# A two-layer sequence encoder on eight cores: second norm woven into the output projection, final norm woven into the last MLP, one set of sums moved to GpSimd

## The chip, the cores and the metric

The kernel runs on all 8 cores of one Trainium2 chip. Each core computes one element of the batch, so the cores run the same program on different data and exchange nothing. The metric is device time in microseconds (us) of the slowest core.

## What is computed

x is 2048 tokens by 1024 channels, in float32. Two layers, each with a token mixer and an MLP, and a norm at the end:

```python
for l in range(2):
    sh1, sc1, g1, sh2, sc2, g2 = split(silu(c) @ ada_w[l] + ada_b[l], 6)
    h = rmsnorm(x, norm1_g[l]) * (1 + sc1) + sh1
    ya, yb, yc, yd = pool(h), ssm(h), rglru(h), gmlp(h)      # 4 branches, 512 wide
    proj   = einsum('blkw,kwd->blkd', [ya, yb, yc, yd], w_branch[l])
    gates  = sigmoid(h @ w_gate[l] + b_gate[l])
    merged = sum over k of gates_k * proj_k
    x = x + g1 * (merged @ w_out[l])
    h2 = rmsnorm(x, norm2_g[l]) * (1 + sc2) + sh2
    x = x + g2 * (square(relu(h2 @ w_ff1[l])) @ w_ff2[l])    # 4096 wide
return rmsnorm(x, final_g)
```

## The kernel before

Every tensor lies channels by tokens: x is 8 chunks of 128 channels by 2048 tokens (`B.xT`), and tokens come in 4 token tiles of 512 (called tt). SBUF is one array named arena with hand-planned addresses, PSUM has 8 banks of 128x512 (ps). There is no scheduler: each engine has a program of its own, run in the order in which it is written, and engines wait for each other by counting semaphores (`Flag.mark` counts, `P.wait_ge` waits). `join` is a barrier of all five engines. SP issues plain DMAs, GpSimd (POOL) issues those that cast float32 weights to bf16.

**Merge (`pe_merge`, `dve_merge`, `act_merge`).** 128 tiles t per layer. A tile is one branch k = t//32 (in the order A, D, B, C), one chunk of 128 output channels (t//4 % 8) and one token tile (t%4). TensorE computes the gate (8 matmuls, L835) and the branch's projection (4 matmuls, L851); ScalarE turns the gate into tanh (L1206); VectorE multiplies (L1704 for the first branch, L1708 for the others) and adds the product into the accumulator `macc`: for the second branch (tiles 32 to 63) with L1712, for the third with L1715, for the fourth with L1719, which writes the merged bf16 rows `mrg`. The products of the later branches lie in two buffers, `mtmp`, used in turn. Between the tiles the RG-LRU branch is computed: its side matmuls on TensorE (L819, L823), long element-wise steps and scans over 1024 or 2048 tokens on VectorE (L1775, L1782, L1787, L1804, L1809, L1816), its activations on ScalarE (L1253, L1268, L1282 to L1291). In layer 0, 40 side pieces also compute the conditioning vector c @ ada_w: each takes four loads of 256 KB (L1953, tensor adaw) into four buffers, which are loaded again only after the piece before has been used, and runs as L805. From tile 86 to 124 such a piece comes every second tile.

**Output projection (L884, L1843).** 32 tiles of 8 matmuls: the outer loop runs over the 8 chunks of output channels, the inner over the 4 token tiles. `wob` holds two blocks of w_out; a block is loaded (L2040) when the block two before it has been used. VectorE adds the result to the saved x (L1843), which SP has read back in 8 transfers of 1 MB, one chunk of channels each.

**Second norm and MLP.** After the projection comes `join("merge")`, and then the second norm of token tiles 0 and 1: ScalarE squares 8x512 elements (L960), TensorE sums over channels with 8 matmuls (L541), ScalarE takes Ln and Exp (L967, L969), VectorE scales (L1386, 8 per token tile) and ScalarE shifts and writes h2 (L975, 8 per token tile). The MLP runs in four parts p of 32 tiles g (L917, first matrix, 8 matmuls each) and 16 tiles o (L930, second matrix, 16 matmuls each); p = 0, 1 belong to token tiles 0 and 1, p = 2, 3 to token tiles 2 and 3. ScalarE squares (L1339), VectorE applies the relu (L1895) and adds the second matrix's result to x (L1909). Weights come by GpSimd's queue (L2050, L2055). In layer 0 the next layer's parameters are computed beside the MLP.

**Final norm (L943, L953, L1361 to L1373, L1923, L1930).** After `join("mlp")`, for each token tile in turn: ScalarE squares (L1361), TensorE sums (L943), ScalarE takes Ln and Exp (L1365, L1367), VectorE scales 8 chunks (L1923), TensorE transposes 32 blocks of 128x128 in float32 (L953), ScalarE and VectorE copy them to two token buffers (L1373, L1930), SP writes them out (L2298).

## Time and profile before

| | us |
|---|---|
| median of 3 runs | 3141.96 |
| lowest, highest | 2934.88, 3181.74 |
| the profiled execution | 2939.01 |
| its span (slowest core, core 4) | 2937.1 |
| spans of the eight cores | 2906.3 to 2937.1 |
| granted TensorE clock of the cores, mean | 0.926 to 0.931 |

The span runs from the first to the last instruction of the slowest core; 1.9 us of the profiled execution lie around it. The eight cores are within 31 us of each other. All times below are of core 4, in us from the span's start. The names after the line numbers are tensors (`arena` is all of SBUF, `ps` is PSUM); PE is TensorE, PEld its weight loads, DVE VectorE, ACT ScalarE, POOL GpSimd, SPq and POOLq the DMA-issuing queues.

### The profile page before, as it was taken

Reading aid. Unit: us, or ns where it says so; the run is one execution under the profiler, and the core shown is the slowest. Engines: PE = TensorE matmul, PEld = TensorE weight load, DVE = VectorE, ACT = ScalarE, POOL = GpSimd, SP = SyncE. Lnnn points to the kernel's source line nnn. Section 1 sums busy time; section 2 is a strip of 40 time slices with the busy share of each in tenths; the row PEclk is TensorE's granted clock in tenths of the full one; section 3 lists DMA queues with packets and bytes.
Section 4 is the critical chain, followed back from the end, with each engine's and each line's share of the span. In section 5 each row is a group of like instructions: output and inputs, shape, how many; then the busy total and the mean of one; then the engine's idle time right before and its main releaser. Section 6 shows DMA issues by size and latency. Waiting matters only on the chain.

```text
span 2937.1 us, 36195 instructions; the slowest of 8 cores (2906.3 to 2937.1 us)
## 1 busy us (share of the span) xinstructions
PE 2510.1 (85%) x11853; PEld 1140.6 (39%) x11853; DVE 1591.3 (54%) x2064; ACT 1211.3 (41%) x1674; POOL 337.7 (11%) x551
## 2 busy tenths in 40 slices
PE   4458878999989969989995888898989979999983
PEld 2223453333333424434442444343434424444442
DVE  5377667577744446656553465757765432333323
ACT  4666553666611042343226455466662040421203
POOL 1152010222223000000000001000000000000000
PEclk8678879999999979999997889999999989999986
DMA  9555562445455435554747744232223434334422
GB/s 256 178 140 136 151 165 60 125 115 138 119 172 162 138 62 102 103 100 70 134 98 177 165 132 103 58 68 35 61 41 83 120 57 87 58 72 70 81 44 107
DMA packets 173478, 318.84 MB, mean 109 GB/s; under 512 B 43816, under 2 KB 95856, under 8 KB 167152
## 3 DMA queue, kind: packets, MB, share of 16 engines
q0 software_dynamic: 62720, 159.68, 28.7%
q1 hardware_dynamic: 108272, 152.65, 17.4%
q10 hardware_dynamic: 2304, 4.20, 0.4%
q8 instruction: 101, 1.65, 0.2%
q14 instruction: 81, 0.66, 0.1%
HBM read 359.08 MB, written 70.35 MB: 146 GB/s over the span
## 4 chain that ended last, share of the span: by engine, by line
PE 67%; DVE 11%; ACT 8%; DMA 7%; issue 6%; SPq 0%; DVEq 0%; POOL 0%; ACTq 0%; POOLq 0%
PE ps L917 15%; PE ps L930 14%; PE ps L835 12%; PE ps L851 5%; PE ps L819 4%; PE ps L884 3%; DMA arena<-x 2%; PE ps L805 2%; PE ps L680 2%; DVE arena L1386 2%; PE ps L684 2%; ACT arena L975 1%; DVE arena L1679 1%; DMA arena<-adaw 1%; PE ps L594 1%
## 5 line engine op out<-in xcount | busy, mean ns | idle before, releaser
L835 PE MATMUL ps<-arena 128*128 128x512 bf16 x2048 | 494.9, 385 | 4.4 <-DMA arena<-wbr 4.4
L917 PE MATMUL ps<-arena 128*128 128x512 bf16 x2048 | 457.9, 385 | 26.9 <-ACT arena L975 16.9
L930 PE MATMUL ps<-arena 128*128 128x512 bf16 x2048 | 450.7, 381 | 14.4 <-DVE arena L1909 14.4
L1339 ACT ACTIVATE arena<-ps 128x512 f32<-128x512 f32 x256 | 152.7, 598 | 421.5 <-PE ps L917 381.9
L1206 ACT ACTIVATE arena<-ps,arena 128x512 f32<-128x512 f32 x256 | 175.0, 688 | 340.2 <-PE ps L835 338.1
L917 PEld LDWEIGHTS ps<-arena 128*128 128x128 bf16 x2048 | 200.9, 98 | 278.8 <-issue 46.4
L835 PEld LDWEIGHTS ps<-arena 128*128 128x128 bf16 x2048 | 198.7, 98 | 268.8 <-issue 42.0
L930 PEld LDWEIGHTS ps<-arena 128*128 128x128 bf16 x2048 | 199.6, 98 | 260.8 <-issue 23.6
L1895 DVE SCALAR_TENSOR_TENSOR arena<-ps,arena 128x512 bf16<-128x512 f32 x256 | 176.7, 691 | 208.7 <-ACT arena L1339 201.1
L851 PE MATMUL ps<-arena 128*128 128x512 bf16 x1024 | 265.1, 381 | 0.0
L1708 DVE SCALAR_TENSOR_TENSOR arena<-arena,ps 128x512 f32<-128x512 f32 x192 | 131.6, 685 | 243.8 <-PE ps L851 206.4
L1909 DVE SCALAR_TENSOR_TENSOR arena<-ps,arena 128x512 f32<-128x512 f32 x128 | 96.0, 752 | 270.0 <-PE ps L930 269.8
L851 PEld LDWEIGHTS ps<-arena 128*128 128x128 bf16 x1024 | 99.0, 98 | 132.2 <-issue 16.3
L1386 DVE SCALAR_TENSOR_TENSOR arena<-arena 128x512 f32<-128x512 f32 x128 | 90.7, 750 | 103.5 <-ACT arena L969 55.3
L819 PE MATMUL ps<-arena 128*128 128x512 bf16 x512 | 120.9, 378 | 2.1 <-DVE arena L1732 1.2
L884 PE MATMUL ps<-arena 128*128 128x512 bf16 x512 | 111.5, 378 | 3.4 <-DMA arena<-wout 2.3
L1953 POOL DMA_DIRECT2D arena<-adaw x160 | 85.9, 552 | 218.1 <-PE ps L805 182.3
L1942 POOL DMA_DIRECT2D arena<-wgate x64 | 34.7, 543 | 660.0 <-PE ps L851 660.0
L1704 DVE SCALAR_TENSOR_TENSOR arena<-arena,ps 128x512 f32<-128x512 f32 x64 | 44.4, 694 | 116.8 <-PE ps L851 95.6
L960 ACT ACTIVATE arena<-arena 128x4096 bf16<-128x4096 f32 x16 | 57.9, 3618 | 119.2 <-SPq L495 61.3
L1253 ACT ACTIVATE arena<-ps,arena 128x512 f32<-128x512 f32 x128 | 86.3, 686 | 49.8 <-DVE arena L1804 37.6
L594 PE MATMUL ps<-arena 128*128 128x512 bf16 x256 | 70.0, 439 | 36.4 <-ACT arena L982 25.6
(223 smaller groups left out, 3321.3 us busy)
## 6 DMA issues: line engine op xcount, KB each, us to landing
arena<-adaw POOLq DMA_DIRECT2D x160, 256.0 KB, 4.3
arena<-wff POOLq DMA_DIRECT2D x32, 1024.0 KB, 10.7
arena<-wff POOLq DMA_DIRECT2D x64, 512.0 KB, 7.3
xscr<-arena SPq DMA_DIRECT2D x8, 2048.0 KB, 17.2
arena<-angscr SPq DMA_DIRECT2D x128, 128.0 KB, 5.2
arena<-wgate POOLq DMA_DIRECT2D x64, 256.0 KB, 3.9
arena<-xscr SPq DMA_DIRECT2D x16, 1024.0 KB, 6.7
arena<-win POOLq DMA_DIRECT2D x8, 1024.0 KB, 18.3
```

What stands on the lines that cost most here:

```text
L594: mm = P.e.matmul(banks[2 + i % 3], lhsT=B.wss[l][:, kc, j * 128:(j + 1) * 128], rhs=B.hT[:, kc, tt * 512:(tt + 1) * 512], start=kc == 0, ...
L819: mm = pe.matmul(bank, lhsT=B.wlr[part][:, kc, :], rhs=B.hT[:, kc, tt * 512:(tt + 1) * 512], start=kc == 0, stop=kc == 7)
L835: mm = pe.matmul(gate_bank(t), lhsT=B.wgb[w % 2][:, kc, :], rhs=B.hT[:, kc, tt * 512:(tt + 1) * 512], start=kc == 0, stop=kc == 7)
L851: mm = pe.matmul(proj_bank(t), lhsT=B.wbb[w % 2][:, kc, :], rhs=rhs[:, tt * 512:(tt + 1) * 512], start=kc == 0, stop=kc == 3)
L884: mm = pe.matmul(banks[(4, 5, 2, 0)[i % 4]], lhsT=B.wob[do % 2][:, kc, :], rhs=B.mrg[kc][:, tt * 512:(tt + 1) * 512], start=kc == 0, stop= ...
L917: mm = pe.matmul(banks[2 + g % 3], lhsT=B.w1b[fi % 2][:, kc, fc % 4 * 128:(fc % 4 + 1) * 128], rhs=B.h2[:, kc, t2 * 512:(t2 + 1) * 512], s ...
L930: mm = pe.matmul(banks[5 + o % 2], lhsT=B.w2b[di % 3][:, fc, :], rhs=B.f1[:, fc, t2 * 512:(t2 + 1) * 512], start=fc == 0, stop=fc == 15)
L1206: P.e.activation(out=B.sgt[t % 3], in_=gate_bank(t), func=AF.Tanh, bias=B.pcol[l][:, R_BG + k * 8 + dch:R_BG + k * 8 + dch + 1], scale=0.5 ...
L1339: act.activation(out=B.fsq[g % 2], in_=banks[2 + g % 3], func=AF.Square).then_inc(f_act.sem, f_act.mark(l, g))
L1386: dve.scalar_tensor_tensor(out=R.tmp[c % 2], in0=B.xT[:, c, sl], scalar=B.modA[l][:, a:a + 1], in1=R.rt[tt % len(R.rt)], op0=ALU.mult, op1 ...
L1708: dve.scalar_tensor_tensor(out=B.mtmp[b], in0=B.sgt[t % 3], scalar=1.0, in1=proj_bank(t), op0=ALU.add, op1=ALU.mult).then_inc(m_prod.sem, ...
L1895: dve.scalar_tensor_tensor(out=B.f1[:, fc, t2 * 512:(t2 + 1) * 512], in0=banks[2 + g % 3], scalar=0.0, in1=B.fsq[g % 2], op0=ALU.is_gt, op ...
```

## The change

Three parts; line numbers move by them, so lines of the changed kernel are given only beside its own rows.

1. **Output projection by token tile, second norm inside it.** The outer loop runs over token tiles, the inner over output chunks. All eight blocks of w_out have a place of their own; TensorE waits for the first six together, then for the last two. x is read back in pieces of four chunks by one token tile (again 1 MB each, in runs of 2 KB in place of 8 KB). The norm of token tiles 0 and 1 is issued within the projection's tiles, and the join after it is gone. The first two blocks of w_ff1 are loaded once the last gate is done.

```diff
-            for do in range(8):
-                P.wait_ge(wo_in[do % 2], l, do)
-                for tt in range(4):
-                    i = do * 4 + tt
+            for tt in range(4):
+                for do in range(8):
+                    i = tt * 8 + do
+                    P.wait_ge(wo_in[do // 6], l, 5 if do < 6 else 7)
...
                     mm.then_inc(m_mm.sem, m_mm.mark(l, "out", i))
+                    if tt in (1, 2) and do == 3:
+                        P.wait_ge(m_sig, l, 126)
+                        pe_rms(P, l, 1, tt - 1, B.m_rms)
...
-                join(P, "pe", ("merge", l))
-                pe_rms(P, l, 1, 0, B.f_rms)
-                pe_rms(P, l, 1, 1, B.f_rms)
...
-                join(P, "act", ("merge", l))
-                act_rms_sq(P, l, 1, 0, B.f_rms)
...
+                P.wait_ge(m_x, l, 7)
+                P.wait_ge(mod_add, l, "h")
+                act_rms_sq(P, l, 1, 0, B.m_rms)
+                act_rms_rt(P, l, 1, 0, B.m_rms)
+                act_rms_h(P, l, 1, 0, B.m_rms, B.h2, half, range(3))
+                P.wait_ge(m_x, l, 15)
+                act_rms_sq(P, l, 1, 1, B.m_rms)
+                act_rms_h(P, l, 1, 0, B.m_rms, B.h2, half, range(3, 8))
+                act_rms_rt(P, l, 1, 1, B.m_rms)
+                act_rms_h(P, l, 1, 1, B.m_rms, B.h2, half)
...
+                    if 13 <= i < 21 or 21 <= i < 29:
+                        dve_rms_part(P, l, 1, (i - 13) // 8, B.m_rms, (i - 13) % 8)
```

GpSimd's program at the end of the merge. In layer 0 the six w_out blocks now come ahead of the loads of the last two conditioning pieces (pieces 38 and 39, used in tiles 122 and 124):

```diff
-                if l == 0:
-                    for i in range(MOD_TILES.index(120) + 1, 40):
-                        late_mod_weights(P, i)
+                P.wait_ge(u_dve, l, "ycst", 3)
+                P.wait_ge(z_mm, l, side_no[l]["zg", 3, 0, 3])
                 for do in range(8):
...
+                    if l == 0 and do == 6:
+                        for i in range(MOD_TILES.index(120) + 1, 40):
+                            late_mod_weights(P, i)
+                        P.wait_ge(z_mm, 0, side_no[0]["mod", 0, 0, 39])
```

GpSimd before, from the loads for the merge's last four tiles of layer 0 on (wgate and wbr are the gate's and the projection's weights):

```order
L1942 DMA arena<-wgate 128x1024
L1943 DMA arena<-wbr 128x512
L1953 DMA arena<-adaw 128x512 x8
L2040 DMA arena<-wout 128x1024 x8
L2072 IOTA arena 128x256
```

GpSimd in the changed kernel, at the same place:

```order
L2030 DMA arena<-wgate 128x1024
L2031 DMA arena<-wbr 128x512
L2135 DMA arena<-wout 128x1024 x6
L2046 DMA arena<-adaw 128x512 x8
L2135 DMA arena<-wout 128x1024 x2
L2150 DMA arena<-wff 128x4096 x2
L2179 IOTA arena 128x256
```

Six of the eight wout transfers have moved ahead of the last eight adaw transfers, and two of the MLP's weight transfers ahead of the iota.

2. **Second branch's sums on GpSimd, with a count of their own.** VectorE keeps the product (L1708); the sum L1712 goes to GpSimd, which issues it in its loop over the tiles, behind the loads of the same tile. A product waits for the sum two tiles before it, since there are two `mtmp` buffers; the third branch waits for the new count.

```diff
-            if t >= 34:
+            if 34 <= t < 66:
+                P.wait_ge(m_psum, l, t - 2)
+            elif t >= 66:
...
+                    if 32 <= t < 64:
+                        pool_sum(P, l, t)
...
+        def pool_sum(P, l, t):
+            sl = slice(t % 4 * 512, (t % 4 + 1) * 512)
+            P.wait_ge(m_prod, l, t)
+            P.e.tensor_tensor(out=B.macc[:, t // 4 % 8, sl], in0=B.macc[:, t // 4 % 8, sl], in1=B.mtmp[t % 2], op=ALU.add).then_inc(m_psum.sem, m_psum.mark(l, t))
```

3. **Final norm inside the last MLP.** Part p = 3 of layer 1 runs its 16 tiles token tile first (all eight blocks of w_ff2 have a place). The squares of a token tile are four activations of two chunks each. The sum over channels is now 32 matmuls with one column each (the squares as weights, a column of ones moving), which puts it on the partitions by token; Ln and Exp then run on 4 columns. TensorE transposes x itself, a piece being 4 transposes into one bank, 32 pieces in all; VectorE scales a piece by the token's factor and by final_g, read from DRAM as rows (`B.fgb`), and writes it to one of four token buffers. The scaling of 8 chunks (L1923) and ScalarE's copies (L1373) are gone, and so is `join("mlp")` in layer 1. TensorE has the sum of token tile 0 at g = 72, of 1 at g = 82, of 2 after o = 56; pieces 0 to 15 after o = 32 to 47, one each; pieces 16 to 27 after o = 57 to 62, two each; 28 and 29, the sum of token tile 3, then 30 and 31 at the end.

```diff
+        def pe_last_sum(P, tt):
+            P.wait_ge(o_act, "sq", tt, 3)
...
+            for n4 in range(4):
+                n = tt * 4 + n4
+                for c in range(8):
+                    mm = P.e.matmul(banks[0][:, n:n + 1], lhsT=B.osq[:, c, n4 * 128:(n4 + 1) * 128], rhs=B.onesb[:, 0:1], start=c == 0, stop=c == 7)
...
+            for c4 in range(4):
+                c = cg * 4 + c4
+                P.wait_ge(f_dve, DEPTH - 1, "x", x_final(n // 4, c))
+                tr = P.e.transpose(out=last_bank(i)[:, c4 * 128:(c4 + 1) * 128], in_=B.xT[:, c, n * 128:(n + 1) * 128], identity=B.ident)
...
+            P.e.scalar_tensor_tensor(out=B.otok[n % 4][:, sl], in0=last_bank(i), scalar=B.ort[:, n:n + 1], in1=B.fgb[:, sl], op0=ALU.mult, op1=ALU.mult).then_inc(o_tok.sem, o_tok.mark(i))
```

VectorE before, at the end of the program (each group of 8 scalings and 4 copies comes four times):

```order
L1895 SCALAR_TENSOR_TENSOR arena<-ps,arena 128x512 x32
L1909 SCALAR_TENSOR_TENSOR arena<-ps,arena 128x512 x16
L1923 SCALAR_TENSOR_TENSOR arena<-arena 128x512 x8
L1930 COPY arena<-ps 128x512 x4
L1923 SCALAR_TENSOR_TENSOR arena<-arena 128x512 x8
```

VectorE in the changed kernel, at the end of its program (L2005 is the MLP's addition to x, L617 the final scaling of a piece; ps1 to ps7 are the banks they read):

```order
L2005 SCALAR_TENSOR_TENSOR arena<-ps6,arena 128x512
L617 SCALAR_TENSOR_TENSOR arena<-ps4,arena 128x512
L617 SCALAR_TENSOR_TENSOR arena<-ps1,arena 128x512
L2005 SCALAR_TENSOR_TENSOR arena<-ps5,arena 128x512
L617 SCALAR_TENSOR_TENSOR arena<-ps7,arena 128x512
L617 SCALAR_TENSOR_TENSOR arena<-ps2,arena 128x512
L2005 SCALAR_TENSOR_TENSOR arena<-ps6,arena 128x512
L2005 SCALAR_TENSOR_TENSOR arena<-ps5,arena 128x512
L2005 SCALAR_TENSOR_TENSOR arena<-ps6,arena 128x512
L617 SCALAR_TENSOR_TENSOR arena<-ps3,arena 128x512
L617 SCALAR_TENSOR_TENSOR arena<-ps4,arena 128x512
L617 SCALAR_TENSOR_TENSOR arena<-ps1,arena 128x512
```

Only the last 8 of 32 scalings (three of them shown) stand behind the last addition to x; the others have moved between the MLP's additions.

## Rows read from the trace of the kernel before

**Rows 1.** The page's first part: busy time, share of the span, instructions.

```profile
span 2937.1 us, 36195 instructions; the slowest of 8 cores (2906.3 to 2937.1 us)
...
PE 2510.1 (85%) x11853; PEld 1140.6 (39%) x11853; DVE 1591.3 (54%) x2064; ACT 1211.3 (41%) x1674; POOL 337.7 (11%) x551
```

**Rows 2.** Chain that ended last, by time: start, us, engine, line, count.

```profile
1014.81 20.89 PE ps L884 x96
1036.80 3.63 ACT arena L960
...
1065.25 9.71 PE ps L917 x32
...
2321.65 34.75 PE ps L884 x160
...
2386.43 56.21 PE ps L917 x248
...
2497.89 55.25 PE ps L917 x256
...
2787.42 55.27 PE ps L930 x256
```

**Rows 3.** Timeline at layer 0's projection end: start, us, engine, line, operation, idle before.

```profile
1034.07 0.75 DVE L1843 SCALAR_TENSOR_TENSOR arena<-ps,arena 128x512 f32<-128x512 f32 x1 [0.97 <-PE ps L884]
...
1046.48 3.61 ACT L960 ACTIVATE arena<-arena 128x4096 bf16<-128x4096 f32 x1
...
1054.15 1.42 DVE L1386 SCALAR_TENSOR_TENSOR arena<-arena 128x512 f32<-128x512 f32 x2 [0.26 <-ACT arena L975]
```

**Rows 4.** Timeline of the end: last addition to x, last copy.

```profile
2842.85 0.75 DVE L1909 SCALAR_TENSOR_TENSOR arena<-ps,arena 128x512 f32<-128x512 f32 x1 [2.70 <-PE ps L930]
...
2933.39 0.69 DVE L1930 COPY arena<-ps 128x512 f32<-128x512 f32 x1 [0.54 <-DMA out<-arena]
```

**Rows 5.** Busy times over 32 transposes: stretch, us, PE PEld DVE ACT POOL, PEclk.

```profile
2880.30:2885.40 5.10, 4.99 (x32) 4.78 (x32) 1.39 (x2) 1.20 (x2) 0.00 (x0) 0.73 0.25 102
```

**Rows 6.** TensorE's timeline over 24 narrow matmuls in layer 0's MLP.

```profile
1493.12 0.17 PE L581 MATMUL ps<-arena 128*128 128x16 bf16 x1
...
1493.93 1.89 PE L930 MATMUL ps<-arena 128*128 128x512 bf16 x8
```

**Rows 7.** A wait of TensorE, 1992 to 2094 us: total, times, longest.

```profile
PE ps L823 <- ACT arena L1253: 11.0, 2, 5.5
```

**Rows 8.** VectorE's timeline before the second of these waits.

```profile
2074.04 2.29 DVE L1787 TENSOR_TENSOR arena<-arena 128x2048 f32<-128x2048 f32 x1 [1.30 <-ACT arena L1291]
...
2077.03 0.69 DVE L1712 TENSOR_TENSOR arena<-arena 128x512 f32<-128x512 f32 x1
2077.64 2.29 DVE L1804 TENSOR_TENSOR_SCAN arena<-arena 128x1024 f32<-128x1024 f32 x1
```

**Rows 9.** Lines L1712 (layer 0, layer 1) and L2068: min/median/max ns, starts.

```profile
L1712 DVE TENSOR_TENSOR arena<-arena x32: 693/694/695, 590.6 to 711.5; 128x512 f32<-128x512 f32 x32
L1712 DVE TENSOR_TENSOR arena<-arena x30: 693/694/695, 1981.4 to 2093.3; 128x512 f32<-128x512 f32 x30
L2068 POOL TENSOR_SCALAR arena<-arena x64: 547/703/2567, 35.4 to 235.0; 128x256 f32<-128x256 f32 x64
```

**Rows 10.** Timeline, layer 0: conditioning pieces and their loads, then w_ff1's.

```profile
861.01 3.88 PE L805 MATMUL ps<-arena 128*32 128x512 f32 x8 [6.79 <-DMA arena<-adaw]
...
949.18 0.55 POOL L1943 DMA_DIRECT2D arena<-wbr  x1
951.89 2.15 POOL L1953 DMA_DIRECT2D arena<-adaw  x4 [2.16 <-PE ps L805]
956.54 2.61 PE L805 MATMUL ps<-arena 128*32 128x512 f32 x8
...
1039.32 1.08 POOL L2050 DMA_DIRECT2D arena<-wff  x2 [0.61 <-issue]
```

**Rows 11.** Busy times of a stretch; last: PEclk, DMA share, GB/s.

```profile
1055.00:1059.00 4.00, 2.47 (x7) 0.96 (x8) 1.72 (x3) 2.89 (x5) 0.00 (x0) 0.74 0.05 10
```

More of the change, by code:

```diff
@@ new lines, in act_last_sq, with act_last_rt @@
+        def act_last_sq(P, tt, k):
+            if tt > 0:
+                P.wait_ge(o_pe, "sum", tt - 1)
+            for c in (2 * k, 2 * k + 1):
+                P.wait_ge(f_dve, DEPTH - 1, "x", x_final(tt, c))
+            P.e.activation(out=B.osq[:, 2 * k:2 * k + 2, :], in_=B.xT[:, 2 * k:2 * k + 2, tt * 512:(tt + 1) * 512], func=AF.Square).then_inc(o_act.sem, o_act.mark("sq", tt, k))
+        def act_last_rt(P, tt):
+            rt = B.ort[:, tt * 4:tt * 4 + 4]
+            P.wait_ge(o_pe, "sum", tt)
+            P.e.activation(out=rt, in_=banks[0][:, tt * 4:tt * 4 + 4], func=AF.Ln, bias=B.epsc[:, 0:1], scale=1.0 / D).then_inc(o_act.sem, o_act.mark("ln", tt))
+            P.wait_ge(o_act, "ln", tt)
+            P.e.activation(out=rt, in_=rt, func=AF.Exp, scale=-0.5).then_inc(o_act.sem, o_act.mark("rt", tt))
```

302 lines of the change are left out of this document (170 added, 132 removed).

## The prediction

> **What bounds the kernel now.** I read the page's first part first: TensorE is busy for 85% of the span, VectorE for 54%, GpSimd for 11% [rows 1]. So time comes back only where TensorE stands still or runs slow. The chain of waits, in order of time, shows where. At the end of the output projection TensorE's chain stops at 1014.81 + 20.89 = 1035.70 us in layer 0 and is back in the MLP's second tile at 1065.25; in layer 1 it stops at 2356.40 and is back at 2386.43 [rows 2]: holes of 29.55 and 30.03 us. The last MLP ends at 2787.42 + 55.27 = 2842.69 [rows 2], and 94.4 us of the span follow. The timeline says what fills these holes: square, sum, Ln and Exp, scale and shift one after the other, each engine waiting for the one before [rows 3, 4]. In the merge TensorE waits little; in the second branch's stretch of layer 1 it loses 11.0 us in two waits for an activation, which itself waits for VectorE's scans [rows 7, 8].
>
> **The second norm inside the projection.** Of a hole, TensorE's own work remains: 16 matmuls of the two sums and 8 of the MLP's first tile. A matmul of 512 columns at the full clock takes 55.25 / 256 = 0.216 us [rows 2], so 24 take 5.2. After the hole TensorE runs slowly at first: 31 tiles took 56.21 us in place of 31 x 8 x 0.216 = 53.5, and in layer 0 four tiles 9.71 in place of 6.9 [rows 2]. A boundary thus costs 30.03 - 5.2 + 2.7 = 27.5 us in layer 1 and 29.55 - 5.2 + 2.8 = 27.2 in layer 0.
>
> Is the norm hidden among the 32 tiles? A tile takes 8 x 0.216 = 1.73 us. VectorE's addition takes 0.75 and one scaling 0.71 [rows 3], together 1.46, so it keeps up by 0.27 a tile. ScalarE has nothing else there; the square takes 3.61 us [rows 3], two tiles; it starts after tile 7's addition, the sum stands after tile 11, the first scaling after tile 13. The second square starts after tile 15 and is done by tile 18, where the scaling of chunk 5 first needs a shift that stands behind it. The last scaling stands after tile 28; its shift is done some 2 us later, while TensorE has 3 tiles and the MLP's first tile, 6.9 us, before it needs it. What is late next is x's last addition, about 1 us after the last tile, and the first MLP tile (1.73 us) covers that. I leave 0.5 us a boundary: -27.2 - 27.5 + 1.0 = **-53.7**.
>
> The bounds of the cover: if VectorE falls four tiles behind (all the output banks), each layer loses 6.9 us, 14 in all. The likeliest cause is that x's read-back meets w_ff1: two transfers of 1024 KB were issued at 1039.32, and the DMA share had fallen to 0.05 in 1055 to 1059 [rows 10, 11], so they keep the engines full for some 15 us. They will now run beside x's third and fourth pieces, but each piece is needed only about 7 us after it is asked for. For this, and for the next layer's parameters, which in layer 0 now start with the MLP and not 28 us ahead of it, I take **+2**, ends 0 and +14.
>
> **A queue that was turned round.** In layer 0 the loads of conditioning piece 38 were issued at 951.89 and used at 956.54, by 4 matmuls (8 rows) in 2.61 us, to 959.15 [rows 10]. Now six wout blocks of 256 KB stand before them on GpSimd's queue, right behind the merge's last pair of 384 KB (issued to 949.7) [rows 10]. At 15 us for 2048 KB [rows 10, 11] these 1920 KB take 14 us, to about 963.5; then come piece 38's own four loads. TensorE starts about 964.5 and finishes about 967, 8 us late; after such a wait (6.79 us idle) a piece took 3.88 us and not 2.61 [rows 10], 1 us more. **+9**. Ends: 0, if the two kinds of load share the engines so that piece 38 is not held up; +16, if piece 39, whose loads wait for 38, is held up too. It isn't hidden by anything: TensorE's program stands at that piece. In layer 1 there are no such pieces; eight wout blocks (2 MB, 15 us) fit into the last eight tiles (8 x 12 matmuls x 0.216 = 21 us).
>
> The Trainium skill (DMA: Bandwidth & Descriptors, SWDGE vs HWDGE vs iDMA) says that descriptors within one queue of an engine start in order; by that rule the 9 us are due, and the end of 0 is not.
>
> **The second branch's sums on GpSimd.** VectorE loses 64 sums of 0.694 us [rows 9], most of them beside TensorE's work and so worth nothing. They count where TensorE waits for the scans: two sums stand between L1787 and the end of the second scan, each moving the next start by 0.77 [rows 8]. Two waits in layer 1, about 1.5 each, and smaller ones in layer 0: at most -5. What does the sum cost on GpSimd? No such sum is in the trace. The nearest row is its scaling of 256 columns, 547 / 703 / 2567 ns [rows 9]; twice that for 512 columns is 1.1, 1.4 or 5.1 us. I take the median's 1.4. The layer-0 tile lasts 120.9 / 31 = 3.9 us, the layer-1 tile 111.9 / 31.5 = 3.55 [rows 9], and a sum has two tiles before its buffer is wanted, so 1.4 is hidden. Behind it on its queue stand the merge's weights (needed five tiles later, hidden) and, in layer 0, conditioning loads, five of them wanted two tiles later with little to spare: 1 us each, +5 together. Sum of the part: **0**, from -5 to the upper end worked out with the rivals.
>
> On the trace 547 to 2567 ns for one shape shows that something stretches a GpSimd operation [rows 9]. The Trainium skill (SBUF — State Buffer, Who interferes with whom) names it: a VectorE instruction with two SBUF inputs and a GpSimd instruction that reads SBUF exclude each other for the whole instruction. By that rule VectorE's step in the scans becomes 2.29 + 1.4 in place of 3.6 [rows 8], and the gain of 5 is gone.
>
> **The final norm inside the last MLP.** After the change, from the last matmul on: addition to x, done 0.9 us later as before [rows 4]; last square of 1024 columns, a quarter of 3.61 [rows 3] and start-up, 1.2; sum of 32 narrow matmuls; Ln and Exp on 4 columns, 0.8 with their waits; 8 scalings of 0.75 as for L1843 [rows 3], 6.2 with their gaps; the last output transfer, from 2934.1 to the span's end, 3.0 [rows 4]. With 0.2 us for each handover and 1.3 for the sum this makes **14.5** in place of 94.4: -79.9.
>
> What moves into the MLP's stream costs its full time there, as TensorE is the bound. Transposes: 32 took 4.99 us at a granted clock of 0.73 [rows 5], 0.114 us each at the full one; 28 pieces of 4 come before the end, 112 x 0.114 = 12.7. Sums: 24 matmuls of 16 columns took 1493.93 - 1493.12 = 0.81 [rows 6], 0.034 each; three sums of 32 make 3.3. One microsecond for switching: +17. ScalarE's squares (0.9 to 1.2 us beside 0.6 in a tile of 1.73, four tiles running) and VectorE's two scalings in a tile of 3.45 are hidden; if the first weren't, 0.3 us a square, 5 in all. Sum: **-62.9**, ends -50 (transposes at twice the price) and -67.
>
> **The sum.** -53.7 + 2 + 9 + 0 - 62.9 = -105.6. From the profiled execution's 2939.0 that gives 2833.4; with the small terms all rounded up, **2834 us**, 3.6% less. The median of the three runs, 3141.96, lies 203 us above that execution, which is 4 us above the lowest; the sum and the range hold for executions like the profiled one, and as a ratio (0.964) for any.
>
> **The rivals.**
> A. The woven norm isn't hidden. VectorE has only 0.27 us a tile to spare, and ScalarE's shift feeds back on it every second chunk; for it speaks that scaling and shift ran at 1.7 us a pair before [rows 3], against it that a tile has room for just one of each. Price up to 14 - 2 = 12, and a slow start of the MLP of 2.7 a layer: 2834 + 17 = 2851.
> B. The tail is not 14.5. If the last MLP part stops for a sum, a transpose or a weight block in its new place, the pieces queue up behind VectorE's additions: one more round like today's is (2937.1 - 2842.7) / 4 = 23.6 us. 2834 + 24 = 2858. Against it: every piece before the last eight has its factor at least one tile ahead.
> C. Nothing of the queue happens: 2834 - 9 = 2825, and with the scans' gain of 5, 2820.
> D. The other side: GpSimd's sum becomes the bound of the second branch. Its slowest rows make 5.1 us; with 0.27 a tile for issuing the merge's weights and 0.2 for the handover the pace is 5.6 us a tile against 3.9 and 3.55: 32 x 1.7 + 32 x 2.05 = 120, and the issues of nine conditioning loads at 2.15 [rows 10] 19 more. 2834 + 139 = 2973, 1.2% slower than before. It ends slower from about 4.4 us a sum on. For it: 2567 ns is in the trace. Against it: the median is a quarter of that, and the long ones need VectorE to be in the way throughout.
> E. The change doesn't do what it says: a wait left in the last part (x's reads in another order) keeps the final norm behind the MLP. Then only the first part's gain remains: 2939 - 54 + 11 = 2896.
>
> **Chances.** The forecast with its own spread, 0.60; A 0.12; B 0.09; C 0.12; D 0.02 whole and 0.02 by half; E 0.03. The range that leaves no more than 2 in 10 out is 2808 to 2870: C and a cheap tail below, A and B above. About 2% is what a measurement of this kernel can tell from no change; 2% below 2939 is 2880. Faster by more: the forecast, A, B, C, 0.93. Within 2%: E, half of D and a share of mishaps, 0.055. Slower by more than 2% needs D and another loss: 0.015.
>
> **What would show it.** TensorE's chain should run from the projection into the MLP with no gap over 2 us in both layers; a gap, or additions of VectorE starting late, speaks for A. Piece 38 should show a wait for adaw of 6 to 9 us in layer 0; none means C. GpSimd's sums should last about 1.4 us, and products should not wait for them; over 4.4 us is D. The last MLP's second matrix should take 55.3 us plus 8 for 16 pieces in part 2, and plus 7 in part 3; from its last matmul to the span's end should be 14 to 16 us, and over 25 is B. The prediction is wrong as a whole if one of the two big terms, 54 and 63, isn't there by half.

## The result, and the profile after

The changed kernel's runs have a median of 2821.24 us (2820.34 to 3005.67), and beside the kernel before it stands at **0.960 [0.957, 0.963]**, for a forecast ratio of 0.964. Some executions, among them two of the three behind the median of before at the head of this document, were disturbed by a lower clock on some cores, so from here on only undisturbed cores are compared, and the forecast is read against the profiled executions: 2939.0 us before and 2820.5 after, that is -118.5 us where -105.6 was forecast.

The page of after, first part (span; engine, busy us, share, instructions), answers to [rows 1]:

```profile
span 2818.9 us, 36267 instructions; the slowest of 8 cores (2803.9 to 2818.9 us)
...
PE 2482.1 (88%) x11949; PEld 1130.4 (40%) x11949; DVE 1541.8 (55%) x1984; ACT 1201.7 (43%) x1670; POOL 458.3 (16%) x616
```

TensorE is busy for 28 us less although it has 96 matmuls more. About a third of that is the final norm's sum over channels, 3.8 us in 128 matmuls of one column after 14.1 us in 32 of 512. More of the span also runs at the full clock, 2.4 GHz: the cores' mean granted clock was 0.926 to 0.931 before and is 0.938 to 0.947 now; how much of the rest is due to it was not worked out. GpSimd has 120 us more, which are the 64 sums.

The chain that ended last in after (start, us, engine and line, count) answers to [rows 2]. L970 is the output projection, L1007 the MLP's first matrix, L1025 its second, L579 the narrow sums, L590 the transposes, L2005 the addition to x, L617 the final scaling:

```profile
1031.38 20.72 PE ps L970 x96
1052.10 8.65 PE ps L1007 x40
...
2314.28 20.72 PE ps L970 x96
2335.00 55.25 PE ps L1007 x256
...
2743.32 31.08 PE ps L1025 x144
2774.40 0.78 PE ps L579 x32
...
2783.86 3.45 PE ps L1025 x16
2787.31 0.87 PE ps L590 x8
...
2801.16 3.47 PE ps L1025 x16
...
2804.79 0.76 DVE arena L2005
...
2812.07 1.97 DVE arena L617 x3
```

Both holes of [rows 2] are gone. 1031.38 + 20.72 = 1052.10 is exactly where the MLP starts, and 2314.28 + 20.72 = 2335.00 again; the MLP then runs at 55.25 us for 256 matmuls from its first tile, so the slow start has gone with the hole. After the last matmul (2801.16 + 3.47 = 2804.63) 14.3 us of the span are left.

To see where the time went I cut both traces at the starts of four lines (the merge's gate, the third branch's sum, the projection, the second MLP matrix) and took the mean over the eight cores, us. "Third branch" runs from the first to the last start of its sum, "fourth branch" from there to the projection's first matmul:

| stretch | before | after | change |
|---|---|---|---|
| start to layer 0's merge | 428.7 | 430.8 | +2.1 |
| first and second branch, layer 0 / layer 1 | 280.8 / 273.9 | 282.3 / 272.2 | +1.5 / -1.7 |
| third branch, 0 / 1 | 130.3 / 113.5 | 131.3 / 114.0 | +1.0 / +0.5 |
| fourth branch, layer 0 | 133.2 | 144.0 | +10.8 |
| fourth branch, layer 1 | 84.1 | 81.9 | -2.2 |
| projection to second MLP matrix, 0 / 1 | 157.6 / 142.1 | 129.2 / 114.0 | -28.4 / -28.1 |
| first MLP and layer 1's front | 682.0 | 684.0 | +2.0 |
| last MLP from its second matrix | 399.9 | 414.4 | +14.5 |
| tail | 94.8 | 14.4 | -80.4 |
| all, mean of the cores | 2920.9 | 2812.4 | -108.5 |

The time of a run is that of its slowest core, and this lay 16.2 us above the mean of its cores before (2937.1) and 6.5 above it after (2818.9). So 10 of the 118.5 us are how far one core lay behind in the two executions compared, and the stages account for 108.5. In nine other undisturbed executions of the kernel before, the slowest core lay only 7.9 to 12.1 us above the mean. But the profiled execution's mean, 2920.9, is low too: over all undisturbed cores it is 2923.5 to 2927.0 on the three chips of the next section. By such means, on one chip, the change is worth 115.5 us, so the forecast's -105.6 is 3 us short by the two profiles and 10 short by the larger sample.

The queue that was turned round. GpSimd's and TensorE's timeline in layer 0 (start, us, engine, line, operation, idle before it) answers to [rows 10]; L2135 loads wout, L2046 a conditioning piece, L891 is a piece's matmuls:

```profile
953.61 3.20 POOL L2135 DMA_DIRECT2D arena<-wout  x6
956.72 2.23 POOL L2046 DMA_DIRECT2D arena<-adaw  x4
969.91 3.66 PE L891 MATMUL ps<-arena 128*32 128x512 f32 x8 [10.10 <-DMA arena<-adaw]
```

The piece's four loads are issued behind six wout blocks, and it is used 969.91 - 956.72 = 13.2 us later; TensorE stands for 10.1 of these, and the piece then takes 3.66 us. The next piece waits for only 0.65.

The sums on GpSimd, all 64 in one line (min/median/max ns, first and last start), answer to [rows 9]:

```profile
L2036 POOL TENSOR_TENSOR arena<-arena x64: 1258/1306/3325, 593.1 to 2077.5; 128x512 f32<-128x512 f32 x64
```

And the timeline of after at a scan tile of layer 1 (L1900 is the scan, L1805 the product), which answers to [rows 8]:

```profile
1982.99 2.28 DVE L1900 TENSOR_TENSOR_SCAN arena<-arena 128x1024 f32<-128x1024 f32 x1
1983.22 3.11 POOL L2036 TENSOR_TENSOR arena<-arena 128x512 f32<-128x512 f32 x1 [4.17 <-DVE arena L1805]
...
1985.19 0.66 DVE L1805 SCALAR_TENSOR_TENSOR arena<-arena,ps 128x512 f32<-128x512 f32 x1
1985.77 2.71 DVE L1900 TENSOR_TENSOR_SCAN arena<-arena 128x1024 f32<-128x1024 f32 x1
```

From scan to scan it is 1985.77 - 1982.99 = 2.8 us, and 3.6 before (from L1787 to the scan L1804 in [rows 8]). The sum that starts inside the first scan takes 3.11 us instead of 1.3, and the scan that starts while a sum is still running takes 2.71 instead of 2.28. TensorE's wait behind it is shorter, by the waits of 1958 to 2080 us (total, times, longest), to be read against [rows 7]:

```profile
PE ps L909 <- ACT arena L1346: 8.6, 2, 4.3
```

11.0 has become 8.6. In layer 0 the conditioning pieces lose as much: they wait 3.0 us for their loads, as shown below, where the kernel before has no such wait.

### The profile page after: what moved, and what is told of

Its sections match the earlier page's. It is cut to its first block, busy times and chain, and to the rows that moved or that the text cites. A ratio compares the mean times of both kernels' runs of the same rounds, so it can differ in the third digit from the quotient of the medians.

```text
span 2818.9 us, 36267 instructions; the slowest of 8 cores (2803.9 to 2818.9 us)
## 1 busy us (share of the span) xinstructions
PE 2482.1 (88%) x11949; PEld 1130.4 (40%) x11949; DVE 1541.8 (55%) x1984; ACT 1201.7 (43%) x1670; POOL 458.3 (16%) x616
## 4 chain that ended last, share of the span: by engine, by line
PE 72%; DVE 9%; DMA 6%; ACT 6%; issue 5%; SPq 1%; POOL 0%; DVEq 0%; ACTq 0%; POOLq 0%
PE ps L1007 15%; PE ps L1025 14%; PE ps L921 13%; PE ps L937 6%; PE ps L970 4%; PE ps L905 4%; PE ps L891 2%; PE ps L767 2%; DMA arena<-adaw 2%; DMA arena<-x 2%; PE ps L772 1%; DVE arena L1481 1%; PE ps L677 1%; ACT arena L1068 1%; DVE arena L1774 1%
## 5 line engine op out<-in xcount | busy, mean ns | idle before, releaser
L921 PE MATMUL ps<-arena 128*128 128x512 bf16 x2048 | 493.8, 384 | 0.0
L1025 PE MATMUL ps<-arena 128*128 128x512 bf16 x2048 | 454.6, 382 | 14.4 <-DVE arena L2005 14.4
L1007 PE MATMUL ps<-arena 128*128 128x512 bf16 x2048 | 450.4, 381 | 11.1 <-DVE arena L1990 9.1
L1299 ACT ACTIVATE arena<-ps,arena 128x512 f32<-128x512 f32 x256 | 175.0, 688 | 352.9 <-PE ps L921 352.5
L1025 PEld LDWEIGHTS ps<-arena 128*128 128x128 bf16 x2048 | 199.6, 98 | 256.0 <-issue 23.8
L1007 PEld LDWEIGHTS ps<-arena 128*128 128x128 bf16 x2048 | 199.2, 98 | 255.0 <-issue 18.6
L1805 DVE SCALAR_TENSOR_TENSOR arena<-arena,ps 128x512 f32<-128x512 f32 x192 | 131.7, 686 | 285.0 <-PE ps L937 235.1
L937 PE MATMUL ps<-arena 128*128 128x512 bf16 x1024 | 266.5, 383 | 0.0
L2005 DVE SCALAR_TENSOR_TENSOR arena<-ps,arena 128x512 f32<-128x512 f32 x128 | 96.0, 752 | 267.7 <-PE ps L1025 267.3
L1481 DVE SCALAR_TENSOR_TENSOR arena<-arena 128x512 f32<-128x512 f32 x128 | 92.0, 749 | 73.6 <-ACT arena L1068 40.7
L2036 POOL TENSOR_TENSOR arena<-arena 128x512 f32<-128x512 f32 x64 | 120.0, 1881 | 71.6 <-DVE arena L1805 71.2
L905 PE MATMUL ps<-arena 128*128 128x512 bf16 x512 | 120.9, 379 | 1.3 <-DVE arena L1828 0.4
L2046 POOL DMA_DIRECT2D arena<-adaw x160 | 86.2, 555 | 195.9 <-PE ps L891 158.8
L970 PE MATMUL ps<-arena 128*128 128x512 bf16 x512 | 111.5, 379 | 0.0
L891 PE MATMUL ps<-arena 128*32 128x512 f32 x320 | 84.6, 620 | 29.7 <-DMA arena<-adaw 23.4
L1068 ACT ACTIVATE arena<-arena 128x512 bf16<-128x512 f32 x128 | 89.0, 720 | 47.8 <-DVE arena L1481 47.6
```

The costliest lines, as they stand in the source:

```text
L891: mm = pe.matmul(bank[g * 32:g * 32 + 32, :], lhsT=B.condz2[:, half * 4 + g, 11 - row:43 - row], rhs=B.adq[g], start=True, stop=True)
L905: mm = pe.matmul(bank, lhsT=B.wlr[part][:, kc, :], rhs=B.hT[:, kc, tt * 512:(tt + 1) * 512], start=kc == 0, stop=kc == 7)
L921: mm = pe.matmul(gate_bank(t), lhsT=B.wgb[w % 2][:, kc, :], rhs=B.hT[:, kc, tt * 512:(tt + 1) * 512], start=kc == 0, stop=kc == 7)
L937: mm = pe.matmul(proj_bank(t), lhsT=B.wbb[w % 2][:, kc, :], rhs=rhs[:, tt * 512:(tt + 1) * 512], start=kc == 0, stop=kc == 3)
L970: mm = pe.matmul(out_bank(i), lhsT=B.wob[do][:, kc, :], rhs=B.mrg[kc][:, tt * 512:(tt + 1) * 512], start=kc == 0, stop=kc == 7)
L1007: mm = pe.matmul(banks[2 + g % 3], lhsT=B.w1b[fi % 2][:, kc, fc % 4 * 128:(fc % 4 + 1) * 128], rhs=B.h2[:, kc, t2 * 512:(t2 + 1) * 512], s ...
```

## The experiments

Ten kernels ran, in three groups, each on one chip with the kernel before beside it. "Core mean" is the mean span of the undisturbed cores over all runs of a kernel. Its standard error is 0.9 to 1.4 us, so a difference of two entries of the last two columns is known to some 4 us either way at best; its reference is the kernel before on the same chip (2923.5, 2926.8 and 2927.0 us in the three groups). The last column is against the changed kernel, which ran again in the second group and stood 115.5 us under the kernel before.

| kernel | ratio to before | core mean | against before | against the changed |
|---|---|---|---|---|
| first part undone | 0.976 [0.968, 0.984] | 2861.3 | -62.2 | +53 |
| sums back on VectorE | 0.955 [0.950, 0.960] | 2807.7 | -115.8 | 0 |
| queue turned back | 0.958 [0.953, 0.963] | 2800.5 | -123.0 | -8 |
| each sum three times | 0.995 [0.991, 0.999] | 2914.4 | -9.1 | +106 |
| changed kernel again | 0.959 [0.956, 0.961] | 2811.3 | -115.5 | |
| second norm behind the projection | 0.979 [0.975, 0.984] | 2868.2 | -58.6 | +57 |
| queue back, sum a tile later | 0.955 [0.953, 0.958] | 2797.6 | -129.2 | -14 |
| queue back, sums on VectorE | 0.958 [0.956, 0.961] | 2803.5 | -123.3 | -8 |
| final norm all at the end | 0.964 [0.962, 0.966] | 2823.3 | -103.7 | +12 |
| woven scalings twice | 0.964 [0.963, 0.966] | 2826.4 | -100.6 | +15 |

### First part undone

Projection by output block, its loads, its join and the second norm as before; the rest as changed.

```diff
-            for tt in range(4):
-                for do in range(8):
+            for do in range(8):
+                for tt in range(4):
...
+                join(P, "pe", ("merge", l))
+                pe_rms(P, l, 1, 0, B.f_rms)
+                pe_rms(P, l, 1, 1, B.f_rms)
```

> The changed kernel with its first part undone: the output projection chunk by chunk, its loads, the join and the second norm behind it as before; the sums on GpSimd and the final norm stay. Theory (the parts add up): the two holes of 27 us between projection and MLP come back and the queue's 11.5 us go, so +46 on the changed kernel's 2820.5: 2866. Rival (the parts lean on each other, or the first part gained by something other than the holes, such as the layer-1 tiles that became 5.8 us shorter): outside 2858 to 2874.

The theory held: 46 us were expected, the two profiled executions differ by 46.2 in the mean of their cores (2858.6 and 2812.4), and its two undisturbed runs took 2870.0 and 2872.5 us. The core mean over all runs was 2861.3, 53 us above the changed kernel when each is read against the kernel before on its chip. Projection to second MLP matrix took 157.9 and 142.3 us, as before the change, and layer 0's fourth branch 133.4, also as before. So this is a net figure: it holds the boundaries, and the queue's loss against them.

### Second norm behind the projection

Here the token-tile order, the loads and the missing join stay, and only the norm moves.

```diff
-                    if tt in (1, 2) and do == 3:
-                        P.wait_ge(m_sig, l, 126)
-                        pe_rms(P, l, 1, tt - 1, B.m_rms)
...
+                P.wait_ge(m_sig, l, 126)
+                pe_rms(P, l, 1, 0, B.m_rms)
+                pe_rms(P, l, 1, 1, B.m_rms)
```

> Projection by token tile, its loads and buffers as changed, but the second norm stands again behind the projection on TensorE, ScalarE and VectorE. Theory (what the first part gains is that the norm is hidden beside TensorE): the time from the projection's end to the MLP's second matrix grows by 24 to 28 us in each layer, 48 to 56 in all, and the projection itself stays at 58 us or less. Rival (part of the gain is the loads' new places and the missing join): the two grow by under 20 each, under 40 in all. Beside it, the fourth branch of layer 1: if its 2 to 6 us less come from x's read-back in runs of 2 KB in place of 8 KB, it stays at 81 to 83 us here, as the reads are kept; if they come from the norm's new place, it goes back to 84 to 88.

The chain of this kernel in layer 1 (L1053 is the square, L624 the sum):

```profile
2300.31 55.27 PE ps L970 x256
2356.57 3.63 ACT arena L1053
2360.34 3.58 PE ps L624 x8
...
2385.49 55.81 PE ps L1007 x248
```

The hole is back, 2355.58 to 2385.49. From the projection's start to the second MLP matrix this kernel takes 155.9 and 141.0 us in the mean of its undisturbed cores, the changed one on the same chip 128.7 and 114.0: +27.2 and +27.0, 54 in all, and +57 for the whole kernel. The theory held. The chain shows one thing more: the projection by token tile runs through in 55.27 us, that is 256 matmuls at 0.216 with no wait. From the first to the last start of its matmuls, the projection of before took 57.6 and 56.0 us in the mean over the cores, and this one takes 55.05 in both layers; in the profiled core of before it had waits for wout (1.2 and 1.1 us) and for VectorE (1.1). The new order and loads thus give 2.5 + 0.9, some 3.5 us that no step of the prediction counted. The fourth branch of layer 1 stayed at 81.7 here, and was 84.1 where x's reads were as before. In the kernel before, the waits of TensorE from 2210 to 2299 us are one:

```profile
PE ps L835 <- DMA arena<-wbr: 4.4, 1, 4.4
```

It isn't in the changed kernel, nor here, and is 1.9 us in the kernel with the first part undone. It ends at 2224.15, after the first two transfers of x's read-back were issued at 2209.89 and long before the first w_out load at 2279.38. So it goes with x's read-back (two transfers of 1 MB, cut by channels before and by tokens now), and neither with the norm's place nor with w_out's loads. All eight cores of before have it, at 0.6 to 4.4 us. Whether the shape or the moment of those reads decides was not tried.

### Woven scalings twice

```diff
+            if which == 1 and tt < 2:
+                P.e.scalar_tensor_tensor(out=R.tmp[c % 2], ...).then_inc(r_xn.sem, r_xn.mark(l, which, tt, c, "first"))
+                P.wait_ge(r_xn, l, which, tt, c, "first")
             P.e.scalar_tensor_tensor(out=R.tmp[c % 2], ...
```

> Each of the 16 scalings of the second norm done twice on VectorE among the projection's tiles. VectorE's spare time is 0.32 us a tile in the changed kernel's trace, a scaling moves the next start by 0.66 to 0.76. Theory (the norm is hidden because there is room for one scaling a tile, and just that): VectorE falls 0.4 to 0.5 us behind in each of 16 tiles, 6 to 8 us in all, of which some 4 are covered by the three tiles behind and the MLP's first tile; TensorE then waits 2.5 to 5.5 us at the MLP's second tile in each layer, 5 to 11 us in all. Rival 1 (there is far more cover): under 1 us in all. Rival 2 (no cover left, every added us counts): 2 x 16 x 0.75 = 24 us.

In the changed kernel VectorE's timeline shows addition and scaling with a third of a microsecond to spare in a tile:

```profile
2328.20 0.75 DVE L1939 SCALAR_TENSOR_TENSOR arena<-ps,arena 128x512 f32<-128x512 f32 x1 [0.32 <-PE ps L970]
2328.87 0.74 DVE L1481 SCALAR_TENSOR_TENSOR arena<-arena 128x512 f32<-128x512 f32 x1
```

With the scaling twice (L1482 and L1484), layer 0 ends like this, L1942 being the addition:

```profile
1050.21 0.74 DVE L1482 SCALAR_TENSOR_TENSOR arena<-arena 128x512 f32<-128x512 f32 x1
...
1050.44 1.89 PE L970 MATMUL ps<-arena 128*128 128x512 bf16 x8 [0.29 <-DVE arena L1942]
1051.06 0.75 DVE L1484 SCALAR_TENSOR_TENSOR arena<-arena 128x512 f32<-128x512 f32 x1
...
1056.11 6.16 PE L1007 MATMUL ps<-arena 128*128 128x512 bf16 x20 [2.06 <-DVE arena L1942]
```

and the table of stretches (us, PE, PEld, DVE, ACT, POOL busy, granted clock, DMA share, GB/s) shows what follows the wait of 2.06 us:

```profile
1052.00:1056.00 4.00, 2.05 (x10) 0.72 (x8) 3.90 (x7) 1.84 (x3) 0.00 (x0) 1.00 0.00 0
1056.00:1060.00 4.00, 3.89 (x11) 1.51 (x12) 0.68 (x2) 0.60 (x1) 1.91 (x3) 0.60 0.41 117
```

Against the changed kernel's run on the second chip the two stages grew by 6.1 and 6.3 us in the mean, 12.4 in all; 5 to 11 were expected. TensorE fell behind inside the projection too (+2.4 us: 1.1 before the second sum, which waited for ScalarE's square, and 1.3 as the banks ran out), then waited 2.1 us (2.5 to 5.5 were expected), and then ran at a granted clock of 0.60 for some 4 us, most of it at the lower level of 1.2 GHz: the rest, 1.6 us, which the expectation had left out. Neither rival fits: there is cover, for one scaling a tile and not for two.

### Queue turned back

```diff
+                if l == 0:
+                    for i in range(MOD_TILES.index(120) + 1, 40):
+                        late_mod_weights(P, i)
                 for do in range(8):
                     if l == 0 and do == 6:
-                        for i in range(MOD_TILES.index(120) + 1, 40):
-                            late_mod_weights(P, i)
```

> The changed kernel with one order turned back: the loads of conditioning pieces 38 and 39 ahead of the first six wout blocks again. Theory (the 10.1 us wait of piece 38 is due to the six blocks in front of it on one queue): the wait falls under 1 us and the time by 11: 2810. Rival (the DMA engines are simply full there, and the wait moves to the wout blocks, which now come last): the projection's first tile waits for wout, and the time stays at 2818 to 2821.

Timeline of this kernel at piece 38:

```profile
958.16 2.16 POOL L2046 DMA_DIRECT2D arena<-adaw  x4 [1.32 <-PE ps L891]
...
962.81 1.05 PE L891 MATMUL ps<-arena 128*32 128x512 f32 x4
...
964.04 1.68 PE L891 MATMUL ps<-arena 128*32 128x512 f32 x4 [0.18 <-DMA arena<-adaw]
```

The loads are there 4.7 us after their issue, and the wait of 10.1 us has gone to 0.18. Layer 0's fourth branch took 133.9 us in the mean, 144.0 and 141.6 in the two profiles of the changed kernel, and 133.2 before: nearly the whole loss of this stage is the order of one queue. For the whole kernel 11 us were expected, and 7.5 came; the ratios to before (0.958 and 0.959) don't tell the two kernels apart, the core means and the stage do.

### Each sum three times

The sum is followed by a subtraction and another sum of the same operands, so the result stays.

```diff
+            for k in range(2):
+                P.e.tensor_tensor(..., op=(ALU.add, ALU.subtract)[k % 2]).then_inc(m_psum.sem, m_psum.mark(l, t, k))
+                P.wait_ge(m_psum, l, t, k)
             P.e.tensor_tensor(..., op=ALU.add)
```

> The changed kernel with each of GpSimd's sums done three times (added, subtracted, added), so that the accumulator of the second branch carries two more roundings. One sum took 1.3 us at the median. Theory of rival D (a pace set by GpSimd once its work per tile is over the tile's 3.9 or 3.5 us): 3 x 1.31 with two handovers is about 4.2, with 0.27 for issues and 0.2 for the product 4.7 a tile, so 32 x 0.8 in layer 0 and 32 x 1.2 in layer 1, plus the conditioning loads' issues of about 10: +70, 2890. Rival (VectorE's two-input steps and GpSimd shut each other out, so that the work adds up with the scans): over 2920. Other rival (the buffers hide it): under 2840.

VectorE's longest wait of 2010 to 2178 us in this kernel:

```profile
DVE arena L1805 <- POOL arena L2039: 83.7, 28, 4.5
```

and its timeline at a scan tile of layer 1:

```profile
2072.97 4.56 POOL L2037 TENSOR_TENSOR arena<-arena 128x512 f32<-128x512 f32 x2
2073.11 0.69 DVE L1805 SCALAR_TENSOR_TENSOR arena<-arena,ps 128x512 f32<-128x512 f32 x1 [2.64 <-POOL arena L2039]
2073.72 2.67 DVE L1883 TENSOR_TENSOR arena<-arena 128x2048 f32<-128x2048 f32 x1
2077.68 1.27 POOL L2039 TENSOR_TENSOR arena<-arena 128x512 f32<-128x512 f32 x1
```

The product now waits for its buffer 28 times in a layer; the first two branches grew by 57 us in layer 0 (339.6 after 282.3) and by 48 in layer 1 (319.8 after 272.2). So the theory (2890) failed and its rival, over 2920 with the work adding up, held: leaving three disturbed runs aside, it took 2924.6 to 2940.6 us. Without a long operation of VectorE beside them three sums and their handovers take 4.06 us (from the product at 2062.02 to that at 2066.08); here two of them take 4.56 us beside an operation of 2.67, where alone they take 2.69, and the tile takes 5.9. Of VectorE's 2.67 us, 1.9 are added to GpSimd's work instead of lying beside it. The pace formula of rival D, the sum plus 0.5 us a tile, knew only the longer of the two engines, and was too cheap.

### Sums back on VectorE, alone and with the queue turned back

```diff
-            if 34 <= t < 66:
-                P.wait_ge(m_psum, l, t - 2)
-            elif t >= 66:
+            if t >= 34:
```

> The changed kernel with the second branch's sums back on VectorE. Theory: what GpSimd's sums give at the scans of layer 1 (2.4 us less wait) they take back at the conditioning loads of layer 0 (3.0 us of waits that were not there): 2820.5 within 2 us, TensorE's wait for adaw in the second branch of layer 0 gone, its waits for the LRU's activation in layer 1 back to two of 5.5 us. Rival (the sums are the 13 us that the change gained beyond the forecast): 2830 or more.

> The loads ahead of wout again, and the second branch's sums back on VectorE: the two parts taken back that gave nothing by the runs so far. Theory (their costs add): -11.2 and -4.0, so 14 to 16 us less than the changed kernel, about 2797 as mean over undisturbed cores, 0.953 of the kernel before. Rival (the two hide in each other, since both hold up conditioning loads on GpSimd's queue): no more than 12 less.

Alone: 115.8 us under the kernel before, where the changed kernel is 115.5 under it. The sums' move gave nothing, as the theory had it; the waits for adaw in layer 0's second branch are gone, and layer 1's two waits for L1346 are back at 5.5 us each (11.0 in all, core 1). In layer 1 the first two branches take 273.5 us with them on VectorE and 272.2 on GpSimd; in layer 0 it is the other way, 280.8 and 282.3. Together with the queue: -123.3 against before, the same as the queue alone (-123.0), and 8 under the changed kernel where 14 to 16 were expected. That is within the rival's bound, but its cause isn't shown: the two prices which the expectation added, 11.2 and 4.0, had been read across two chips. Each against the kernel before on its own chip they are 7.5 and 0.3, and these do add up to 7.8; differences as small as 0.3 and 4.0 lie within the error.

### Queue turned back, and the sum a tile later

```diff
-                    if 32 <= t < 64:
-                        pool_sum(P, l, t)
+                    if 33 <= t < 65:
+                        pool_sum(P, l, t - 1)
```

> Layer 0's last conditioning loads ahead of the wout blocks again, and GpSimd issues tile t's sum one tile later, behind that tile's loads. Theory (queue +11.2, and the conditioning loads held up by the sums +3): 13 to 15 us less than the changed kernel, with the waits for adaw in layer 0's second branch at 0 to 1 us in place of 3.0. Rival (a product then waits for its buffer, as the sum comes a tile later): second branch longer by 0.3 us a tile, 20 us in all, and 5 to 10 us more than the changed kernel.

13.7 us less than the changed kernel on its chip, as the theory said. By the profiles of the two on this chip, 7.8 of it lie in layer 0's fourth branch (133.8 after 141.6), where the queue acts, and 3.5 in its first two (279.3 after 282.8), where the sum's place does; 11 and 3 were expected. The waits for conditioning weights from 430 to 715 us, first in the changed kernel and then in this one:

```profile
PE ps L891 <- DMA arena<-adaw: 3.0, 4, 1.0
```

```profile
PE ps L891 <- DMA arena<-adaw: 1.2, 1, 1.2
```

The first two branches of layer 0 take 279.3 us, less than in any other kernel here. A sum issued in its own tile holds GpSimd's queue until the product is there, and the loads behind it with it: over both layers GpSimd stood 71.2 us before its sums in the changed kernel and 19.6 here. With the queue mended in both, and on one chip, this kernel's core mean is 5.9 us under that with the sums on VectorE (2797.6 and 2803.5; the ratios' intervals, 0.953 to 0.958 and 0.956 to 0.961, overlap). So the sums' move does seem to give a few us once they are issued a tile later. This is the fastest version here: its undisturbed runs took 2808.0 to 2808.9 us, the changed kernel's on the same chip 2816.9 and 2818.3.

### Final norm all at the end

The sums, transposes, squares and scalings of the final norm as changed, but behind the last matmul, one token tile after the other.

```diff
-                            for piece in last_pieces(o):
-                                pe_last_tr(P, piece)
...
+            P.wait_ge(f_dve, DEPTH - 1, "x", 63)
+            for tt in range(4):
+                pe_last_sum(P, tt)
+                for piece in range(tt * 8, tt * 8 + 8):
+                    pe_last_tr(P, piece)
```

> The changed kernel with every piece of the final norm (sums, transposes, squares, scalings, outputs) behind the last MLP's last matmul, in the same code and order, four token tiles one after the other. Theory (what stands in the MLP's stream costs its own time, as TensorE is the bound): the last MLP goes from 414.5 back to 400 us, and the tail from 14.3 to 60 to 95 us, so the kernel is 46 to 81 us slower than the changed one. The lower end is four times eight scalings of 0.75 with the outputs beside them and a square and its sum of about 5 us ahead of each; the upper end is the tail of the kernel before, 94.4. Rival (the 14.5 us in the MLP come from something else than these pieces, such as the third part's loads or more waits): the MLP stays at 410 or more.

Its chain (L1023 is the MLP's second matrix):

```profile
2733.32 55.27 PE ps L1023 x256
...
2789.60 3.91 ACT arena L599 x4
...
2793.75 0.99 PE ps L579 x32
```

and its last 34 us in the table of stretches:

```profile
2795.00:2829.00 34.00, 20.22 (x224) 16.93 (x222) 22.31 (x32) 13.12 (x20) 0.00 (x0) 0.85 0.62 248
```

The MLP went back to 399.9 us, so the 14.5 in it are these pieces and nothing else. But the tail was 40.7 us and not 60 to 95, and the kernel only 12 us slower than the changed one. VectorE is busy for 22 of these 34 us, scaling straight out of the bank, and the outputs move beside it at 248 GB/s. The gain of the third part, 66 us, is thus mostly not overlap: 94.8 - 40.7 = 54 us come from the shorter way of computing it, and 12 from its place in the MLP (26.3 off the tail for 14.6 in the stream). How the 54 divide among the sum by columns, the scaling out of the bank and the four token buffers was not tried.

## Where the prediction failed, and where it held

**The steps that failed.** The forecast was 2834 us and the profiled execution took 2820.5; the two big gains were both there, and both were a little larger than their terms. The first step that failed is the second norm's term: it counted the holes and the slow start behind them, and put at nothing the waits inside the old projection, 3.5 us for both layers, which went too (-56.5 for -53.7). The second is the final norm's term: what moves into the MLP's stream was put at 17 us and measured 14.5 (-65.9 for -62.9), and the mechanism that the term stands for, a norm hidden in the MLP, brings only 12 of those 66 us. The runs showed in its place a way of computing the norm that takes 40.7 us with nothing hidden, where the old one took 94.8. A third step, the price of rival D and of VectorE's scan beside a sum, failed without moving the time.

**The second norm, -53.7.** Both norm and slow start vanished as worked out: 54 us with only the norm's place changed. The margin of VectorE was 0.32 us in the tile shown, forecast 0.27. Rival A is out; the doubled scaling shows the place from which it would have come. What the prediction missed is that the projection itself had waits, 3.5 us for both layers, and the two boundaries together changed by -56.5.

**The read-back and the parameters, +2.** Not seen: no wait for x's read-back shows on TensorE, and layer 1's fourth branch became 2.2 us faster. First MLP and front took +2.0 in the mean, but that stretch ran from 681.4 to 687.0 in the kernels here whatever the edit.

**The queue, +9.** The step held: +10.8 in the stage in one profile and +8.4 in the other, and 8 in whole kernels. TensorE stood for 10.1 us at piece 38, where the sign to look for was 6 to 9, and piece 39 was hardly touched. The Trainium skill (DMA: Bandwidth & Descriptors, SWDGE vs HWDGE vs iDMA) has it that descriptors within one queue of a DMA engine start in order; the trace agrees, with 13 us from issue to use behind 1.5 MB of wout and 4.7 without them. Rival C is out.

**The sums on GpSimd, 0.** Right in sum, with both parts smaller than their bounds: -1.7 in layer 1 and +1.5 in layer 0. The duration was well chosen at 1.4 (median 1.31), but the mean is 120.0 / 64 = 1.88, as those beside a VectorE operation take up to 3.3. The Trainium skill (SBUF — State Buffer, Who interferes with whom) says that a VectorE operation with two SBUF inputs and a GpSimd one that reads SBUF exclude each other. The trace agrees for the most part, with 3.11 us for a sum of 1.3 begun inside a scan; what was wrong was the price that the prediction drew from it, a step of 2.29 + 1.4. The step is 2.8 us, as here mostly the sum stands behind the scan and not the scan behind the sum, and nobody is waiting for the sum. With three sums a good part of the exclusion is paid, and rival D's formula, which had no term for it, was too cheap: at 4.1 us of sums a tile the kernel lost 106 us already, near the 120 that the formula gave for 5.1 us. The formula is also misread at one point: with its own numbers the change ends slower from about 4.6 us a sum on, not 4.4.

**The final norm, -62.9.** Measured -65.9: the tail 14.4 us in the mean for 14.5 forecast, the stream +14.5 for 17. A piece of four transposes costs 0.44 us as forecast (0.87 / 2), a sum of 32 one-column matmuls 0.78 and not 1.1, and the switching nothing that shows. Rivals B and E are out. That the tail came out at 14.5 is in part luck, by these rows of after:

```profile
2804.79 0.75 DVE L2005 SCALAR_TENSOR_TENSOR arena<-ps,arena 128x512 f32<-128x512 f32 x1 [3.64 <-PE ps L1025]
...
2808.68 5.36 DVE L617 SCALAR_TENSOR_TENSOR arena<-ps,arena 128x512 f32<-128x512 f32 x8 [3.14 <-ACT arena L606]
```

From the last matmul (2804.63) to the first scaling it is 4.1 us where about 5 were forecast, the eight scalings take 5.4 for 6.2, and from their end at 2814.04 to the span's end it is 4.9, where the last output was put at 3.0. And the prediction's account, a norm that is hidden inside the MLP, is true for only 12 of the 66 us. I compared the old tail with the new end and never asked what the new code takes unhidden. That it is 41 us was first seen in the last experiment, where my expectation still began at 60.

**The sum.** By the means of the cores: -56.5 + 10.8 - 0.2 - 65.9, and +3.4 for the stretches with no term of their own, make -108.4 against -105.6. The result of -118.5 between two profiled executions has 10 us more from how far the slowest core lay behind the others: the sum was started from 2939.0, an execution whose slowest core lay 16.2 us above the mean, and the prediction had no term for that. So 2834 stands 13.5 us above 2820.5: 10 by that lag, and the rest by terms that were off in both directions. By the core means on one chip, -115.5, the terms together are 10 us short, and no profile of before shows where the 7 us beyond -108.5 lie.

What stays open: those 7 us, why the slowest core of before lagged by 16 us in this execution and by 8 to 12 in nine others, and whether shape or moment of x's reads removed the wait for wbr.

## What to carry to other kernels

Before crediting a gain to overlap, work out what the new code takes with no overlap at all; here the shorter code was worth over four times its place. When a block of loads moves on a queue, list every load that now stands behind it, as one small load behind 1.5 MB cost TensorE 10 us; and let an engine that also issues loads run its compute a step later than its inputs come, not at the moment they are due. Weaving a norm into a matmul stream worked here with 0.3 us of spare time a tile, but a single operation more a tile showed at once.

## What the runs showed of the hardware

Behind a wait of 2.06 us, and three of 0.2 to 0.3 us before it, the granted clock of TensorE fell to 0.60 in the next 4 us, so a small gap cost nearly twice its length. A longer wait on its own left no such mark, as on core 6 of the kernel before, where TensorE had been busy until then:

```profile
2210.54 1.89 PE L835 MATMUL ps<-arena 128*128 128x512 bf16 x8 [2.87 <-DMA arena<-wbr]
```

The eight matmuls took 1.89 us, and the granted clock was 1.00 over the 4 us from 2210.50 on. On core 4, the wait of 4.4 us at the same place was followed by 0.57 over 2224 to 2228 us.

Of a VectorE operation with both operands in SBUF and a sum on GpSimd one waited for most of the other's time (two sums of 2.69 us took 4.56 beside an operation of 2.67), while the product, which reads one operand from PSUM, took its 0.66 to 0.69 us with a sum beside it.
